# Angle sums and sine products of a diagonal scan moved from VectorE to GpSimd

## The diff under test

The 32 angle sums and the 32 sine products leave VectorE's instruction stream. GpSimd issues the same operations on the same tiles: both first angle sums at the start, then for each tile the sine product, which waits for the half angles and for the last use of the buffer that it overwrites, and behind it the angle sum of the tile after the next. The semaphores between the engines stay.

```diff
+            @block.gpsimd
+            def _(pool):
+                square = lambda a: a.rearrange("p (a b) -> p a b", a=16)
+
+                def angle_sum(t):
+                    hi = turns[:, t, 16:32].unsqueeze(2).to_broadcast([P, 16, 16])
+                    lo = turns[:, t, 0:16].unsqueeze(1).to_broadcast([P, 16, 16])
+                    nc.gpsimd.tensor_tensor(square(angle[:, t % 2, :]), hi, lo, ALU.add).then_inc(
+                        angle_ready.sem, angle_ready.up())
+
+                def sine(t):
+                    pool.wait_ge(half_ready.sem, half_ready.at(3 * t + 3))
+                    if t >= 2:
+                        pool.wait_ge(rot_used.sem, rot_used.at(t - 1))
+                    nc.gpsimd.tensor_tensor(W[:, t % 2, 1, :], half_sin, half_cos, ALU.mult).then_inc(
+                        rot_ready.sem, rot_ready.up())
+                    if t + 2 < NT:
+                        angle_sum(t + 2)
+
+                angle_sum(0)
+                angle_sum(1)
+                for t in range(NT):
+                    sine(t)
+
             @block.vector
             def _(dve):
...
-                def angle_sum(t):
-                    hi = turns[:, t, 16:32].unsqueeze(2).to_broadcast([P, 16, 16])
-                    lo = turns[:, t, 0:16].unsqueeze(1).to_broadcast([P, 16, 16])
-                    tt(square(angle[:, t % 2, :]), hi, lo, ALU.add).then_inc(angle_ready.sem, angle_ready.up())
-
-                def sine(t):
-                    dve.wait_ge(half_ready.sem, half_ready.at(3 * t + 3))
-                    tt(W[:, t % 2, 1, :], half_sin, half_cos, ALU.mult).then_inc(rot_ready.sem, rot_ready.up())
-                    if t + 2 < NT:
-                        angle_sum(t + 2)
-
-                angle_sum(0)
-                angle_sum(1)
...
-                sine(0)
...
-                    if t + 1 < NT:
-                        sine(t + 1)
```

More of the change, by code:

```diff
@@ L1042, in _ @@
                 both = lambda x: x.rearrange("p i b t -> p (i b) t")
-                square = lambda a: a.rearrange("p (a b) -> p a b", a=16)
-                def angle_sum(t):
-                    hi = turns[:, t, 16:32].unsqueeze(2).to_broadcast([P, 16, 16])
-                    lo = turns[:, t, 0:16].unsqueeze(1).to_broadcast([P, 16, 16])
-                    tt(square(angle[:, t % 2, :]), hi, lo, ALU.add).then_inc(angle_ready.sem, angle_ready.up())
-                def sine(t):
-                    dve.wait_ge(half_ready.sem, half_ready.at(3 * t + 3))
-                    tt(W[:, t % 2, 1, :], half_sin, half_cos, ALU.mult).then_inc(rot_ready.sem, rot_ready.up())
-                    if t + 2 < NT:
-                        angle_sum(t + 2)
-                angle_sum(0)
-                angle_sum(1)
                 tt(both(carried), both(s5h[:, :, :, :]), every_b(AR, 16), ALU.mult)
```

## The computation

```python
mag = jnp.exp(lam_re * step)
ab_re = mag * jnp.cos(lam_im * step)
ab_im = mag * jnp.sin(lam_im * step)
...
bu_re = jnp.einsum('blgc,gnc->blgn', uf, bb_re)
bu_im = jnp.einsum('blgc,gnc->blgn', uf, bb_im)
a_re = jnp.broadcast_to(ab_re, bu_re.shape)
a_im = jnp.broadcast_to(ab_im, bu_re.shape)
pw_re, pw_im, h_re, h_im = lax.associative_scan(
    cplx_affine_combine, (a_re, a_im, bu_re, bu_im), axis=1)
...
y = jnp.einsum('gcn,blgn->blgc', c_re, h_re) - jnp.einsum('gcn,blgn->blgc', c_im, h_im)

def memory_kv(mem, p):
    mn = rmsnorm(mem, p['norm_mem_w'])
    k = (mn @ p['xa_wk']).reshape(bsz, MEM_LEN, XA_HEADS, XA_HEADDIM)
    v = (mn @ p['xa_wv']).reshape(bsz, MEM_LEN, XA_HEADS, XA_HEADDIM)
```

## Baseline

| what | before |
|---|---|
| busy in the span: TensorE, VectorE, ScalarE, GpSimd | 1484.5, 688.7, 381.7, 78.4 us |
| busy from 340 to 360 us, inside the scan: TensorE, VectorE, ScalarE, GpSimd | 20.00, 19.59, 9.61, 0.00 us |
| start of the first tile's first product (L1078), of the second's | 246.64, 252.81 us |
| GpSimd tensor_tensor of 128x264 f32, three groups of 14 (L1438, L2250, L1444), mean of one | 760, 742, 740 ns |

### One profiled run, no edit

One profiled execution on the slowest core, in us unless ns is written; L12 is line 12 of the kernel. 1 busy time (PEld: TensorE's weight loads), 2 busy tenths in 40 slices (PEclk: granted clock), 3 DMA queues, 4 the chain that ended last, 5 costly groups with the idle time before them and its releaser, 6 DMA issues. The chain is left out here.

```text
span 1570.1 us, 20682 instructions
## 1 busy us (share of the span) xinstructions
PE 1484.5 (95%) x8088; PEld 1042.3 (66%) x8096; DVE 688.7 (44%) x1831; ACT 381.7 (24%) x1008; POOL 78.4 (5%) x129
## 2 busy tenths in 40 slices
PE   7999998999989799999999699969999999999996
PEld 4888886777778678888886387754544454445433
DVE  3546418999956760000445101131433333333436
ACT  3010103444432431111112111132222222222214
POOL 1110100000000020010000000010000000000001
PEclk9999999999999999999999799979999999999998
DMA  9744454344342757444657946318999999999991
GB/s 263 241 148 142 126 173 132 121 146 157 121 156 97 232 168 267 160 137 131 214 215 256 365 136 243 133 55 362 412 402 399 408 408 395 407 408 407 394 423 75
DMA packets 204847, 378.31 MB, mean 241 GB/s; under 512 B 25315, under 2 KB 159759, under 8 KB 179778
## 3 DMA queue, kind: packets, MB, share of 16 engines
q1 hardware_dynamic: 200090, 372.75, 65.3%
q10 hardware_dynamic: 4664, 4.28, 0.8%
HBM read 364.49 MB, written 11.54 MB: 239 GB/s over the span
## 5 line engine op out<-in xcount | busy, mean ns | idle before, releaser
L934 PE MATMUL ps<-ring,M 128*128 128x256 f32 x1024 | 231.7, 384 | 0.0
L2463 PE MATMUL ps<-ring,M 128*64 128x512 f32 x1024 | 223.3, 594 | 0.4 <-ACT M L2624 0.4
L934 PEld LDWEIGHTS ps<-ring,M 128*128 128x128 f32 x1024 | 192.8, 191 | 34.0 <-issue 8.8
L642 PE MATMUL ps<-X,ring 128*128 128x264 f32 x896 | 204.7, 390 | 0.0
L642 PEld LDWEIGHTS ps<-X,ring 128*128 128x128 f32 x896 | 170.5, 192 | 29.4 <-issue 0.4
L2463 PEld LDWEIGHTS ps<-ring,M 128*64 128x64 f32 x1024 | 72.1, 137 | 137.8 <-issue 137.0
L1875 PE MATMUL ps<-X,ring 128*128 128x264 f32 x512 | 117.7, 386 | 1.6 <-PEq L1245 1.6
L2316 PE MATMUL ps<-X,ring 128*128 128x264 f32 x512 | 118.5, 391 | 0.0
L320 PE MATMUL ps<-SH,ring 128*128 128x264 f32 x512 | 114.2, 386 | 1.3 <-ACT M L947 1.3
L2521 PE MATMUL ps<-SH,M 128*64 128x512 f32 x512 | 113.4, 595 | 1.3 <-DVE XT L2901 1.3
L2316 PEld LDWEIGHTS ps<-X,ring 128*128 128x128 f32 x512 | 97.1, 192 | 19.2 <-issue 1.7
(11 more groups left out here) (493 smaller groups left out, 1606.8 us busy)
## 6 DMA issues: line engine op xcount, KB each, us to landing
SH<-in_moe_w_down SPq DMA_DIRECT2D x32, 2048.0 KB, 12.4
ring<-in_moe_w_gate SPq DMA_DIRECT2D x64, 1024.0 KB, 12.3
ring<-in_moe_w_up SPq DMA_DIRECT2D x64, 1024.0 KB, 14.2
ring<-in_w_in SPq DMA_DIRECT2D x14, 2048.0 KB, 8.3
ring<-in_xa_wk SPq DMA_DIRECT2D x8, 2048.0 KB, 9.1
ring<-in_xa_wv SPq DMA_DIRECT2D x8, 2048.0 KB, 9.0
ring<-in_w_out SPq DMA_DIRECT2D x8, 2048.0 KB, 8.6
ring<-in_xa_wq SPq DMA_DIRECT2D x8, 2048.0 KB, 8.2
```

Of the source, the lines that this page charges most:

```text
L642: mm = nc.tensor.matmul(ps[:, n % 4, 0:T], w[:, d, o * P:(o + 1) * P], xn[:, d, :], start=(d == 0), stop=(d == KB - 1))
L934: mm = nc.tensor.matmul(ps[:, kv_bank(s), a * 256:(a + 1) * 256], memT[:, k, a * P:(a + 1) * P], w[:, k, :], start=(k == 0), stop=(k == KB ...
L2463: mm = nc.tensor.matmul(ps[64 * e:64 * e + 64, 0, :], xg[:, p % 3, k, e, :], gate_up_unit(e, half)[:, :, k % 8, :], start=(k == 0), stop=( ...
```

## Forecast, written ahead of the run

The prediction took TensorE to set the scan's end, with VectorE nearly as full. VectorE would gain 0.2 us a tile, 6 us in all, but only half of TensorE's 4.5 us wait would go: 2.2 us, to 1570.8 us, range 1566 to 1582.

## Timing with the edit

The edit hardly moved the run time (+0.19%).

The kernel became slower: 1576.76 us (median of 20 runs, 1575.15 to 1577.95) against 1573.4 us before, measured beside it. The ratio is 1.0019, with a 95% interval of 1.0013 to 1.0025.

A forecast was written before the change was run, and what follows sets the result against it.

The forecast's parts named there:

- TensorE and VectorE were both full: In the scan, 340 to 360 us: TensorE busy 20.00 us, VectorE 19.59 us, with TensorE setting the end.
- The bound on the gain: In the scan, a shorter VectorE stream gives back at most TensorE's waits, 3.2 and 4.5 us, about 7.7 us.
- GpSimd's own pace does not bind: In the scan, GpSimd needs about 0.74 us for each moved operation; half of its time stays free.
- The loss to contention: GpSimd's sine, released together with VectorE's last additions of a tile, likely costs VectorE one loss a tile, taken as 0.5 us.
- The mechanism: VectorE's last additions read two SBUF tiles and lose to GpSimd's sine; the angle sum mostly falls on products reading PSUM.
- 0.5 us lost of 0.68 us saved: VectorE gains about 0.2 us a tile: Per scan tile, two operations of 0.34 us leave VectorE, less contention; 6 us gained in all.
- the second step: TensorE's waits in the scan: the first stays, half of the 4.5 us behind ScalarE goes, 2.2 us gained.
- The way to the other side: Both GpSimd operations hold VectorE up for 0.74 us each; tiles 0.8 us longer, 24 us over 30 tiles, about 1597 us.

## Looking back

### Why the prediction failed

The forecast was a gain of about 2 us, and the kernel lost 3.4 us (1573.4 to 1576.76 us); the range, 1566 to 1582 us, held the result only because it was wide. The main cause: taking two operations out of VectorE's stream made each tile of the scan longer, 6.39 us instead of 6.24 us on average, because the sine on GpSimd runs just when VectorE's last addition needs SBUF, and because the operations that left had been covering VectorE's waits. The longer tile made TensorE's transposes of the memory's keys wait 8.0 us instead of 4.5 us for ScalarE's copies, and that is the 3.5 us by which the scan's stage grew. Where GpSimd's sine was merely started some 0.8 us later, the same change gave 1567.19 us, 6 us less than before.

Point by point:

- That TensorE and VectorE were both full, with TensorE a little ahead as the one that sets the end, was right. The bound on the gain, TensorE's two waits of 7.7 us in all, was not exceeded: the best variant, with the sine started later, gained 6.1 us. Not all of this came from the waits: the transposes' wait of 4.5 us was gone, the other, 3.2 us for the second tile, stayed, and TensorE was busy for 1.3 us less in the stage, which no run explains.
- That GpSimd's own pace does not bind was right: it was busy for 53 us of the stage's 212.8 us, and ScalarE waited for its results only at the start of the scan, 3.0 us.
- The loss to contention was put at 0.5 us a tile and measured 0.53 us: the last addition took 0.95 us instead of 0.42 us. That the figure came out so close is in part luck, since it was taken from a single pair of wider products, one slowed by 0.42 us. The mechanism was as foreseen: the additions read two SBUF tiles; the products that read PSUM and one SBUF tile lost nothing, even where, with the sine started later, both GpSimd operations ran beside them. The Trainium skill says the same in "SBUF — State Buffer", section "Who interferes with whom": a VectorE instruction with two SBUF inputs contends with a GpSimd instruction that reads SBUF, and one with at most one SBUF input, outside its two-port modes, does not. The traces of the kernel after, and of the variant with the later sine, agree: 0.95 against 0.42 us for the addition with and without the sine beside it, and 0.69 us for the product in both.
- The step that failed is the sum "0.5 us lost of 0.68 us saved: VectorE gains about 0.2 us a tile", with the time of the two operations that leave as what is saved and the contention as the only loss. It lacked a term. The two operations that left had stood between a tile's last addition and the next tile's waits, and VectorE could go through those waits while they ran: the next product overlapped its predecessor by 0.09 us. Without them it has to wait for its own last addition to end and then go through two more waits, which are fulfilled already: an idle 0.30 us, so 0.39 us a tile. With it the sum for a usual tile is 0.53 + 0.39 - 0.67 = 0.25 us more, as measured (1.25 against 1.00 us from the start of the last addition to that of the next product). Two variants take one term out at a time. With the sine started later, 0.39 - 0.67 = -0.28 us, and 0.72 us were measured. With only the order of those waits changed, so that the open one came last, the gap was 0.13 us: 0.53 + 0.22 - 0.67 = 0.08 us, and 1.08 us were measured. The mean tile was 6.29 us there and the time 1573.67 us, the level of the kernel before.
- From there the second step turned over as well, that half of the 4.5 us which the transposes wait for ScalarE would go: it held only for a shorter tile. ScalarE stores a tile's last states, in order, before it copies keys out of PSUM, so a longer tile moves those copies back, and the wait grew to 8.0 us. That a longer tile is enough for this was shown without GpSimd: the kernel before with three of VectorE's products split, which made the tile 0.2 us longer, had a transposes' wait of 7.5 us and took 1578.3 us.
- The way to the other side that was named, both GpSimd operations holding VectorE up in full, did not happen: only the sine did, for 0.53 us. The angle sum, expected beside products that read PSUM, ran beside the end of the delayed addition and in the gap behind it; an addition with a sine and no angle sum beside it took the same 0.95 us. The kernel ended on the other side by a smaller and different cost.

The profiled executions, one of each kernel, side by side (waits and busy time of TensorE within the scan's stage; a fall is a stretch of 4 us with a mean granted clock of 0.72 or less):

| VectorE's mean tile | wait of the key transposes | all waits | busy | falls of the clock | median time | kernel |
|---|---|---|---|---|---|---|
| 5.97 us | none | 3.3 us | 200.17 us | 1 | 1567.19 us | changed, sine started later |
| 6.24 us | 4.5 us | 7.7 us | 201.50 us | 1 | 1573.4 us | before |
| 6.29 us | 4.4 us | 6.5 us | 203.19 us | 2 | 1573.67 us | changed, other order of waits |
| 6.39 us | 8.0 us | 11.1 us | 201.64 us | 1 | 1576.76 us | changed |
| 6.44 us | 7.5 us | 9.6 us | 204.67 us | 3 | 1578.3 us | before, three products split |

The times stand in the order of the tiles, with or without GpSimd, but the tile is not all that is in them. Each further fall of TensorE's clock goes with about 1.6 us more busy time (203.19 and 204.67 against 201.50 us). So the loss of the changed kernel is waiting, while that of the kernel with split products is for the larger part longer busy time at a lower clock; how much of this the longer tile brought on is not shown.

### What to carry to other kernels

An operation in the stream of an in-order engine may cover the waits behind it; before moving it away, read the distance from the last operation that stays to the next one that stays, and ask what is left in that gap. If work goes to GpSimd, choose the event that starts it so that it runs beside VectorE's operations on PSUM: here that choice alone was worth 9.6 us (1576.76 against 1567.19 us). Put the wait that is really open last, behind those that are long fulfilled.

### What the runs showed of the hardware

Fulfilled waits were not free when nothing ran in front of them. The gap behind the last addition was 0.13 us in the first tiles of the changed kernel, which have no waits for old outputs and copies yet, and 0.30 us in the later ones: two fulfilled waits, 0.17 us. With both ahead of the open wait the later tiles had 0.13 us too. One of the first tiles:

```profile
257.69 0.95 DVE L1102 TENSOR_TENSOR work<-X 128x256 f32<-128x256 f32 x1
...
258.77 0.69 DVE L1086 TENSOR_TENSOR X<-ps,X 128x512 f32<-128x512 f32 x1
```

GpSimd lost less than VectorE where they met: its sine took 0.90 us against 0.73 us and its angle sum 0.80 us against 0.62 us where both ran beside products that read PSUM, while VectorE's addition went from 0.42 to 0.95 us. The addition just before that one, which had started 0.11 us ahead of the sine, kept its 0.42 us.

TensorE's granted clock fell for a few microseconds at a time behind some of its waits, so a wait could cost more than its own length. In the kernel before, TensorE waited 3.2 us for VectorE's second tile, until 254.2 us; the table by stretches (busy time and count of TensorE, its weight loads, VectorE, ScalarE and GpSimd, then the granted clock, the DMA share and GB/s) shows the mean clock at 0.66 right behind it, between 1.2 and 2.4 GHz, and back at full after 260 us:

```profile
256.00:260.00 4.00, 4.00 (x14) 3.31 (x13) 3.93 (x9) 1.13 (x3) 0.00 (x0) 0.66 0.00 0
260.00:264.00 4.00, 4.00 (x20) 3.53 (x19) 3.86 (x9) 1.30 (x7) 0.00 (x0) 1.00 0.00 0
```

With VectorE's products split, and GpSimd idle, the stretch from 340 to 350 us, which begins with a wait of 1.9 us for the copied keys, had 0.83; in the changed kernel the like wait, also 1.9 us and until 337.28 us, was followed by 1.00. Nor does the wait for the second tile decide it: 2.1 us long in the changed kernel and with the other order of waits, it was followed by 1.00 from 256 to 260 us in the first and by 0.72 in the second. These runs don't settle which waits bring it on.
